# Interleaving attention tiles with the convolution and the gated-delta recurrence of a two-tile group

### Which function is being tuned?

```python
def trunk_layer(x, c, conv_left, s0, band_cache, ...):
    sh1, sc1, g1, sh2, sc2, g2 = modulation(c, w_mod, b_mod)
    h = rmsnorm(x, norm1_g) * (1 + sc1) + sh1
    proj = h @ w_in                                   # 1024 -> 3592
    ...
    o_a, conv_state, s = mixer_a(proj, conv_left, s0, conv_w, a_log, dt_bias, gdn_norm_g)
    qb = rmsnorm(proj[..., QB:KB].reshape(B, T, B_HEADS, B_DH), qn_g)
    kb = rmsnorm(proj[..., KB:VB].reshape(B, T, B_HEADS, B_DH), kn_g)
    vb = proj[..., VB:IN_COLS].reshape(B, T, B_HEADS, B_DH)
    o_b = band_attention_prompt(qb, kb, vb, rel_bias)
    ...
    x = x + g1 * (jnp.concatenate([o_a, o_b], axis=-1) @ w_out)
    h = rmsnorm(x, norm2_g) * (1 + sc2) + sh2
    x = x + g2 * (jnp.square(jax.nn.relu(h @ w_up)) @ w_down)

def mixer_a(proj, conv_left, s0, conv_w, a_log, dt_bias, gdn_norm_g):
    qkv, conv_state = causal_conv_silu(proj[..., QA:GA], conv_left, conv_w)   # 4 taps, 1536 channels
    q, k = l2norm(q) * A_DK ** -0.5, l2norm(k)
    ...
    o, s = gated_delta_chunked(q, k, v, beta, g, s0)   # the state s runs from chunk to chunk
    o = rmsnorm(o, gdn_norm_g) * jax.nn.silu(gate)
```

### What does the change do?

The attention of the group's first tile is recorded between the convolution's channel blocks; its `tile_front` stands ahead of the convolution. The attention of the second tile starts in the first tile's recurrence: its `tile_front` is recorded after the recurrence's first step, on the banks SC0, SC1, PV and PJ, then one attention step after every second recurrence step. What is left of it runs in the second tile's recurrence. `tile_back(0)` moves to after the third step of that recurrence. The keys' store moves into the attention's first step (`on_norm`, passed by `make_attn`), and the next group's load of x is recorded between the two recurrences. No operation of the computation is added or removed.

```diff
@@ -592,7 +592,7 @@
             E("dve", "tensor_tensor", [OT, GSIL], [MIXA], out=mix_bf[:, 0:512], in0=ot[:], in1=gsil[:], op=ALU.mult)
             yield
 
-        def attn_tile(b, ti, tglob, slot_of):
+        def attn_tile(b, ti, tglob, slot_of, on_norm=None):
             trb = pbk[TR].bitcast(BF16)
             mix_bf = mixb2[ti]
             MIXB = MIXB2[ti]
@@ -605,6 +605,8 @@
                 v8 = bsb[:, i * 512:(i + 1) * 512].rearrange("p (h e) -> p h e", h=8)
                 E("dve", "tensor_tensor", [BSB[i], SMA], [BSB[i]], out=v8, in0=v8, in1=ap3(small, 128, [[1, 8], [0, 64]], off=64 + i * 8), op=ALU.mult)
                 E("dve", "tensor_tensor", [BSB[i], QKG], [BSB[i]], out=v8, in0=v8, in1=ap3(qkg8, 128, [[0, 8], [1, 64]], off=64 * i), op=ALU.mult)
+            if on_norm is not None:
+                on_norm()
             yield
             E("act", "copy", [BSB[0], BSB[1]], [QKN], out=qkn_bf[:], in_=bsb[:, 0:1024])
             sl = slot_of(tglob)
@@ -667,7 +669,7 @@
                 else:
                     DMA("sp", xg[sl][:, ti, :], xp[b, (t0 + ti) * 128:(t0 + ti + 1) * 128, :], [], [XG[sl][ti]], XG[sl][ti])
 
-        def run_group(g, b, t0, ntl, is_sample, sidx):
+        def run_group(g, b, t0, ntl, is_sample, sidx, pre_conv=None):
             sl = g % 2
             N = 128 * ntl
             for ti in range(ntl):
@@ -715,6 +717,7 @@
                         E("pe", "matmul", [HT[ti], WIN[k]], PBK[bank], pst, lhsT=hT[:, k, ti * 128:(ti + 1) * 128], rhs=win_sb[:, k, c0:c1], start=(k == 0), stop=(k == 7))
                     return bank, pst
                 mixer_inputs.append(bproj)
+            side = pre_conv(mixer_inputs) if pre_conv is not None else None
             pend = None
 
             def conv_final(j):
@@ -733,7 +736,15 @@
                 if pend is not None:
                     conv_final(pend)
                 pend = j
+                if side is not None:
+                    try:
+                        next(side)
+                    except StopIteration:
+                        side = None
             conv_final(pend)
+            if side is not None:
+                for _ in side:
+                    pass
             bank = next_full()
             for ti in range(ntl):
                 for j in range(8):
@@ -759,11 +770,11 @@
             else:
                 E("pool", "tensor_copy", PCB, [CCTX], out=cctx[:], in_=pcv[:, :, N:N + 3])
 
-        def tile_front(b, ti, tseq, bproj, is_sample, sidx, n_keep_from):
+        def tile_front(b, ti, tseq, bproj, is_sample, sidx, n_keep_from, banks=None):
             for i, (c0, c1) in enumerate(((QB_, KB_), (KB_, VB_), (VB_, IN_COLS))):
-                bank, pst = bproj(c0, c1)
+                bank, pst = bproj(c0, c1, banks=banks)
                 E("act" if i != 1 else "dve", "copy" if i != 1 else "tensor_copy", PBK[bank], [BSB[i]], out=bsb[:, i * 512:(i + 1) * 512], in_=pst)
-            bank, pst = bproj(GA_, BA_)
+            bank, pst = bproj(GA_, BA_, banks=banks)
             gsil, GSIL = gsil2[ti], GSIL2[ti]
             E("act", "activation", PBK[bank], [GSIL], out=gsil[:], in_=pst, func=AF.Tanh, scale=0.5)
             E("dve", "scalar_tensor_tensor", PBK[bank] + [GSIL], [GSIL], out=gsil[:], in0=gsil[:], scalar=1.0, in1=pst, op0=ALU.add, op1=ALU.mult)
@@ -773,22 +784,21 @@
                 r0 = (tseq - n_keep_from) * 128
                 P.stores.append(P.add("sp", lambda e: e.dma_start(out=vb_p[b, r0:r0 + 128, :], in_=bsb[:, 1024:1536]), reads=[BSB[2]], dma_buf=BSB[2]))
 
-        def tile_body(b, ti, tseq, tglob, slot_of, is_sample, sidx, n_keep_from):
-            g1 = gdn_tile(b, ti, is_sample)
-            g2 = attn_tile(b, ti, tglob, slot_of)
-            next(g2)
-            if is_sample:
-                P.stores.append(P.add("sp", lambda e: e.dma_start(out=kn_s[sidx], in_=bsb[0:16, 512:1024]), reads=[BSB[1]], dma_buf=BSB[1]))
-            elif tseq >= n_keep_from:
-                r0 = (tseq - n_keep_from) * 128
-                P.stores.append(P.add("sp", lambda e: e.dma_start(out=kb_p[b, r0:r0 + 128, :], in_=bsb[:, 512:1024]), reads=[BSB[1]], dma_buf=BSB[1]))
-            alive = [g1, g2]
-            while alive:
-                for gen in list(alive):
-                    try:
-                        next(gen)
-                    except StopIteration:
-                        alive.remove(gen)
+        def make_attn(b, ti, tseq, tglob, slot_of, is_sample, sidx, n_keep_from):
+            def on_norm():
+                if is_sample:
+                    P.stores.append(P.add("sp", lambda e: e.dma_start(out=kn_s[sidx], in_=bsb[0:16, 512:1024]), reads=[BSB[1]], dma_buf=BSB[1]))
+                elif tseq >= n_keep_from:
+                    r0 = (tseq - n_keep_from) * 128
+                    P.stores.append(P.add("sp", lambda e: e.dma_start(out=kb_p[b, r0:r0 + 128, :], in_=bsb[:, 512:1024]), reads=[BSB[1]], dma_buf=BSB[1]))
+            return attn_tile(b, ti, tglob, slot_of, on_norm)
+
+        def step(gen):
+            try:
+                next(gen)
+                return True
+            except StopIteration:
+                return False
 
         def tile_back(ti):
             trb = pbk[TR].bitcast(BF16)
@@ -876,18 +886,41 @@
                     E("pool", "tensor_copy", XG[so], [VRING[t]], out=vring[:, t, :, 0:64], in_=stg[:, t * 512:(t + 1) * 512].rearrange("p (h e) -> p h e", h=8))
             if g == 0 or is_sample or groups[g - 1]["sample"]:
                 load_x(g, b, t0, ntl, is_sample, sidx)
-            sl, N, bprojs = run_group(g, b, t0, ntl, is_sample, sidx)
             nkf = 0 if is_sample else NT - KEEP
             slot_of = (lambda t: t) if is_sample else (lambda t: t % RING)
-            for ti in range(ntl):
-                tseq = t0 + ti
-                tile_front(b, ti, tseq, bprojs[ti], is_sample, sidx, nkf)
-                if ti > 0:
-                    tile_back(ti - 1)
-                tile_body(b, ti, tseq, 4 if is_sample else tseq, slot_of, is_sample, sidx, nkf)
+            tg0 = 4 if is_sample else t0
+
+            def pre_conv(bprojs, b=b, t0=t0, is_sample=is_sample, sidx=sidx, nkf=nkf, slot_of=slot_of, tg0=tg0):
+                tile_front(b, 0, t0, bprojs[0], is_sample, sidx, nkf)
+                return make_attn(b, 0, t0, tg0, slot_of, is_sample, sidx, nkf)
+            sl, N, bprojs = run_group(g, b, t0, ntl, is_sample, sidx, pre_conv)
+            g0 = gdn_tile(b, 0, is_sample)
+            att1 = None
+            rnd = 0
+            while step(g0):
+                rnd += 1
+                if ntl > 1:
+                    if rnd == 1:
+                        tile_front(b, 1, t0 + 1, bprojs[1], is_sample, sidx, nkf, banks=[SC0, SC1, PV, PJ])
+                        att1 = make_attn(b, 1, t0 + 1, t0 + 1, slot_of, is_sample, sidx, nkf)
+                    elif rnd % 2 == 0 and att1 is not None:
+                        if not step(att1):
+                            att1 = None
             if g + 1 < len(groups) and not groups[g + 1]["sample"] and not is_sample:
                 Gn = groups[g + 1]
                 load_x(g + 1, Gn["b"], Gn["t0"], Gn["ntl"], False, 0)
+            if ntl > 1:
+                g1 = gdn_tile(b, 1, is_sample)
+                rnd = 0
+                while step(g1):
+                    rnd += 1
+                    if rnd == 3:
+                        tile_back(0)
+                    if att1 is not None and not step(att1):
+                        att1 = None
+                if att1 is not None:
+                    for _ in att1:
+                        pass
             tile_back(ntl - 1)
             finish_conv_ctx(b, N, G["last"], is_sample, sidx)
             group_tail(b, sl, ntl, t0, is_sample, sidx)
```

### What does the profiler show before the change?

How to read it: one execution, slowest core, us unless ns; L and a number is a source line. 1 busy time by engine, 2 the same in 40 slices (tenths; PEclk the granted TensorE clock), 3 DMA queues, 4 the chain that set the end, 5 groups by cost and what they waited for, 6 DMA issues and landing times.

```text
span 11014.6 us, 132941 instructions; the slowest of 8 cores (10912.6 to 11014.6 us)
## 1 busy us (share of the span) xinstructions
PE 5789.4 (53%) x43468; PEld 4400.9 (40%) x43468; DVE 3299.3 (30%) x6807; ACT 2896.4 (26%) x5886; POOL 1864.5 (17%) x2403
## 2 busy tenths in 40 slices
PE   5155555555555555555555455555555555555433
PEld 5144433444444344444433344444434334444323
DVE  0122333323223333222233333333223333333222
ACT  0122232222222322222223223222222322222211
POOL 0111111111111111111211111111111111111111
PEclk9866666666666666666666677777766667777666
DMA  7722211222321112222311122222321112222322
GB/s 159 119 77 77 63 49 50 69 70 80 89 77 54 48 58 71 77 69 79 91 56 58 50 68 77 77 69 81 89 77 56 52 54 69 77 69 81 76 80 80
DMA packets 335171, 805.30 MB, mean 73 GB/s; under 512 B 99616, under 2 KB 149152, under 8 KB 334368
## 3 DMA queue, kind: packets, MB, share of 16 engines
q1 hardware_dynamic: 279232, 769.08, 22.6%
q0 software_dynamic: 55264, 27.71, 2.2%
HBM read 761.62 MB, written 62.76 MB: 75 GB/s over the span
## 4 chain that ended last, share of the span: by engine, by line
PE 40%; DVE 18%; ACT 12%; issue 11%; DMA 10%; POOL 6%; DVEq 1%; another core or an unknown queue 1%; ACTq 0%; POOLq 0%; SPq 0%
PE pb L229 40%; DMA wring<-wu_s 4%; DVE cacc L229 4%; DMA wring<-wd_s 2%; POOL small L229 2%; ACT hT L229 2%; DVE Yb L229 2%; POOL t L229 2%; DVE hT L229 2%; DVE small L229 2%; ACT Pb L229 2%; DVE scb L229 1%; ACT em L229 1%; DMA cctx<-sconv 1%; DVE kn L229 1%
## 5 line engine op out<-in xcount | busy, mean ns | idle before, releaser
L229 PE MATMUL pb<-hT,wring 128*128 128x256 bf16 (+1 forms) x8704 | 1123.3, 295 | 319.1 <-ACT hT L229 151.0
L229 DVE TENSOR_TENSOR xg<-pb,xg 128x512 f32<-128x512 f32 x264 | 170.3, 686 | 3416.4 <-PE pb L229 3416.4
L229 PE MATMUL pb<-R,wring 128*128 128x256 bf16 (+1 forms) x8704 | 1072.5, 288 | 138.1 <-POOL R L229 77.5
L229 PEld LDWEIGHTS pb<-hT,wring 128*128 128x128 bf16 x8704 | 885.9, 107 | 555.5 <-issue 400.5
L229 PEld LDWEIGHTS pb<-R,wring 128*128 128x128 bf16 x8704 | 877.1, 104 | 315.6 <-issue 174.7
L229 POOL TENSOR_TENSOR R<-ctnh 128x256 bf16<-128x256 f32 (+1 forms) x1088 | 653.8, 601 | 987.0 <-ACT ctnh L229 905.6
L229 PE MATMUL pb<-win_sb,hT 128*128 128x512 bf16 (+1 forms) x2640 | 632.9, 402 | 141.6 <-DVE hT L229 117.0
L229 ACT ACTIVATE cacc<-pb,modT 128x256 f32<-128x256 f32 (+1 forms) x544 | 225.1, 464 | 1654.6 <-PE pb L229 1654.6
L229 DVE SCALAR_TENSOR_TENSOR cacc<-R,cw,cacc 128x256 f32<-128x256 f32 (+1 forms) x1224 | 582.8, 476 | 131.5 <-DVE cacc L229 3.8
L229 ACT ACTIVATE ctnh<-pb 128x256 f32<-128x256 f32 (+1 forms) x1088 | 356.6, 375 | 976.5 <-PE pb L229 788.4
L229 PE MATMUL pb<-identb,xn_bf 128*128 128x128 bf16 x1056 | 131.8, 303 | 879.9 <-ACT xn_bf L229 758.6
(11 more groups left out here) (156 smaller groups left out, 9714.3 us busy)
## 6 DMA issues: line engine op xcount, KB each, us to landing
wring<-wu_s SPq DMA_DIRECT2D x544, 512.0 KB, 4.3
wring<-wd_s SPq DMA_DIRECT2D x544, 512.0 KB, 4.3
wring<-wo_s SPq DMA_DIRECT2D x136, 512.0 KB, 6.6
xg<-xp SPq DMA_DIRECT2D x64, 512.0 KB, 4.7
y_p<-xg SPq DMA_DIRECT2D x64, 512.0 KB, 3.2
xg<-w_mod SPq DMA_DIRECT2D x24, 1024.0 KB, 5.6
wring<-w_up POOLq DMA_DIRECT2D x16, 512.0 KB, 12.9
wu_s<-wring SPq DMA_DIRECT2D x16, 512.0 KB, 5.2
```

Source lines behind the costliest of these rows:

```text
L229: return P.add(eng, lambda e: getattr(e, meth)(*a, **kw), reads=reads, writes=writes)
```

### What were the times without the change?

| what | value |
|---|---|
| time, median of 2 runs (range) | 10935.17 us (10920.72 to 10949.61) |
| profiled execution: its time; span of its slowest core | 11016.2 us; 11014.6 us |
| spans of the 8 cores | 10912.6 to 11014.6 us |
| PE, PEld busy | 5789.4 us (53%), 4400.9 us (40%) |
| DVE, ACT, POOL busy | 3299.3 us (30%), 2896.4 us (26%), 1864.5 us (17%) |
| mean granted clock, cores 0 to 3; 4 to 7 (medians) | 0.707; 0.691 |
| chain that ended last | PE 40%, DVE 18%, ACT 12%, issue 11%, DMA 10%, POOL 6% |
| HBM traffic | 75 GB/s over the span |

### What happened to the run time?

The edit cost 5.8% of the run time.

The changed kernel took 11,595.24 us (median of 11 runs, 11,537.43 to 11,760.82), the kernel before 10,964.15 us (median of 10). The ratio is 1.0575, with a 95% interval of 1.0551 to 1.0599: slower by 631 us. In some executions the cores of one die or of both ran slower at a lower granted clock, so the times of the experiments, and of the kernel before that was measured beside them (10,965.3 us for the first four, 11,006.0 us for the last), are taken from the undisturbed runs alone.

What follows compares the result with a forecast made beforehand. No engine is full over the group; VectorE bounds the convolution and latency the recurrence. Net +16 us a group, +510 us over 32 groups, less 70 us for the clock, gave 11,370 us, range 11,000 to 11,620.

Steps and rivals of the forecast that it cites:

- attention hides well in a recurrence that is bound by latency and badly in a convolution that is bound by VectorE: Convolution: about 2.5 us of VectorE work per block while TensorE stands still; recurrence: VectorE works only 20.75 of 44 us.
- The projections to the first recurrence: Stretch holding the first tile's projections and the convolution: +9 late start, +20 attention, -7 copies and norm taken away.
- +9 for the late start: Convolution: VectorE meets `tile_front`'s copies first, begins about 6 us later, and loses two blocks done during a 9.07 us wait.
- +20 for attention: Convolution: attention's own VectorE work, about 14 us, becomes about 20 us with waits inside the in-order queue.
- -7 for the norm that no longer stands ahead of the recurrence: Ahead of the first recurrence: the first tile's copies and norm are taken away, -7 us a group.
- The first recurrence, with the second tile's projections and norm in its chain: First recurrence: 8.01 us of projections and the second norm stand in its chain, less overlap, +12 us a group.
- Between the recurrences: From second tile's projections to its first recurrence matmul: about 12 us of the 20.2 us are taken away.
- The second recurrence without its attention: Recurrence: what attention adds to one recurrence is taken away, -6 us a group.
- The clock: First projections: TensorE pauses less and might be granted more clock than 0.52 to 0.56, 70 us off in all.
- The strongest way to the other side: Exposed waits vanish, attention in the convolution shrinks to 14 us, feed-forward clock rises: 10,650 us; 0.13 for faster by over 2%.

Runs made afterwards that it cites:

- the first four: Recurrence half alone 11,034.6 us; convolution half alone 11,594.5 and 11,641.4; whole change with first-tile attention cut smaller 11,348.2; only first tile's projections ahead of convolution 11,330.2.
- the last: Against the kernel with only the first tile's projections ahead of the convolution, those projections spread over its blocks: 10,992.6 us, ratio 0.9986 to the kernel before.

### Why was the prediction right?

The forecast was slower, 11,370 us with a range of 11,000 to 11,620; measured were 11,595 us, in the range but at its upper end: a rise of 631 us where 435 were forecast. Its reason was that attention hides well in a recurrence that is bound by latency and badly in a convolution that is bound by VectorE.

**The main cause** is what the change puts into VectorE's queue at the convolution. With only the convolution half of the change (the first tile's projections ahead of the convolution, its attention between the blocks) the kernel took 11,594.5 and 11,641.4 us, the whole loss; with only the other half (the second tile's projections and attention in the first recurrence) it took 11,034.6 us against 10,965.3 before. The convolution's loss has three parts, in us for each of 32 groups. The first tile's projections ahead of the convolution cost 10.4: VectorE stood before copies of results that TensorE had not made yet, and began the first block 25.1 us after the projections instead of 4.2. The same projections spread over the convolution's blocks cost nothing (10,992.6 us, ratio 0.9986). Attention between the blocks costs some 15 more, of which 8.0 vanished when its steps were cut at three places so that a block stood where VectorE had waited (6.7 between cores at the same granted clock); this alone took the changed kernel from 11,595 to 11,348 us. The other 7 are what is left: attention's work and shorter waits still made the blocks take 14 us longer in one group, of which 4 to 5 come back ahead of the recurrence, where the norm no longer stands; the blocks also began 2.6 us sooner there than with the projections alone. That this remainder is the work alone was not tested by itself. Of the whole, 6.2 come back in the first recurrence when it runs without attention.

Point by point, in us for a group:

- The projections to the first recurrence: forecast +22 (+9 for the late start, +20 for attention, -7 for the norm that no longer stands ahead of the recurrence). Measured +25.7. All three have the right sign and the right cause, but the sizes of the first two are better than their working. In the traces of one group each, the blocks end 11.8 us later for the start (44.2 to 56.0 us after the projections begin) and 21.5 for attention, and 6.7 come back (the time from the last block to the first recurrence matmul fell from 14.2 to 7.5). The forecast let the convolution begin about 6 us later; it began 20.9 us later, and because the old wait of 9.07 us fell away, 11.8 of them were left at the end of the blocks. And it took attention for 14 us of work and 6 of waits; there were 11.1 of work and 10.4 of waits. That the sums came so near is in part luck.
- The first recurrence, with the second tile's projections and norm in its chain: forecast +12, measured +11.8 (43.0 to 54.8).
- Between the recurrences: forecast -12, measured -10.9 (21.0 to 10.1).
- The second recurrence without its attention: forecast -6, measured -6.4 (43.3 to 36.9).
- The clock: forecast 70 us back in all, for a higher granted clock in the first projections. It did not come. Over the first 15 us of projections the granted clock was 0.81, against 0.80 before, and over the whole stretch to the first recurrence 0.60 against 0.66. The rest of the group, mostly feed-forward, was 1.9 us shorter in the two traces compared, 61 us in 32 groups, but that goes with the clock which the two profiled cores were granted there, 0.82 against 0.77: on a core of the kernel before where it was 0.82 too, the rest took 133.5 us against the 133.3 of the changed kernel.

What the forecast lacked is thus mostly the stretch to the first recurrence, 3.7 us a group or 118 in all: the late start of the convolution (9 forecast, 11.8 measured) and attention in it (20 against 21.5) were too small. Then there is the clock term of 70 us, and the two sample groups with the end, which the sum left out and whose part of the span grew by 40 us.

The strongest way to the other side that the prediction named was attention shrinking to its bare 14 us in the convolution, with a faster feed-forward, for 10,650 us. In the changed kernel it did not come. With the steps cut it nearly did: the waits were down to 3.4 us and the blocks took 14 us longer for attention, and yet the kernel took 11,348 us, 1.0355 of before. Nor do these 6 us lead to 10,650: in 32 groups they are 192 us, not 720, and the rest had no price of its own.

The idea behind the change has a counterpart in the Trainium skill, in Perfetto Trace Analysis, section Optimization Strategy: where the busiest engine changes from regime to regime, interleaving the regimes may help. The traces here show a condition under which it doesn't. Attention also needs VectorE, and the regime it was moved into was the one in which VectorE was full, while TensorE, idle there for 21.7 us before the change, was not what ended the stretch. The Trainium skill, in PSUM — Partial Sum Buffer, section Engine vs sequencer instructions, says that the queues of ScalarE, VectorE and GpSimd are strictly first in, first out. The traces agree: 3.16 us before the norm's multiply, in which VectorE started none of the ready convolution blocks, and 0.80 us once such a block was recorded ahead of it.

The other half of the change teaches the second lesson. It moved the second tile's projections out of the 21 us between the recurrences and saved 10.9 us there, and shortened the second recurrence by 6.4, but the work cost 18.0 us in the first one (36.8 us bare, 54.8 with it), and alone it made the kernel 0.7% slower. A shift from one chain bound by latency to another is worth only what the second chain can hide.

### What carries over to other kernels?

Before interleaving, list for each stretch the one engine that is full, and move work there only if it hardly uses that engine; the idle time of the others is no room. When work is recorded between the steps of a stream that keeps an in-order queue full, cut it where the queue would wait for another engine, so that no instruction reaches it long before its operand is ready: three such cuts were worth 8.0 of the 15 us that attention cost a group. And record copies of a matmul's result behind what the copying engine could do meanwhile, not ahead of it: that was worth all of the 10.4 us that the projections cost. Both together were not run. If they add up, a group would take 332.2 - 10.4 - 8.0 = 313.8 us, an estimate from these measurements, which is the 313.9 us of the kernel before and no gain.

### What did the runs show of the hardware?

- Exp and tanh side by side cost no reload of ScalarE's tables: attention's exponentials now alternate with the convolution's tanh, and the profile counts 69 table loads of 1283 ns before and after. The Trainium skill (ScalarE: Activation LUTs, section Table sets: the hidden batching unit) states that exp and tanh share a table set, and this trace agrees. Each group has two loads, and one of them stands ahead of its first tanh. In the changed kernel that is the gate's, so the load is 1.28 of the 5.48 us that VectorE waits for it:

```profile
4119.38 1.28 ACT L229 ACT_TABLE_LOAD   x1 [1.50 <-PE pb L229]
```

- A raise to a power on 128x16 values took GpSimd 2.9 us, and VectorE stood 3.16 us for it; of all of attention's norm, this was the longest wait on another engine.
- TensorE's clock counted in one stretch and not in the other. With only the first tile's projections moved, the stretch from the first projection to the first recurrence took 70.0 us in a group where the granted clock over it was 0.59 and 65.3 to 66.0 us in those where it was 0.66. The recurrence did not go by it: before, the first one took 42.6 us in the 16 groups whose granted clock was under 0.55 and 43.4 us in the others, and the second one of the changed kernel, without attention, took 36.9 us at a mean of 0.51, close to the lower of the two levels (0.50, 1.2 of 2.4 GHz).
